# Chunk-carry expansion of an S5 layer folded into the output projection

**Trace summary.** How to read it: one execution, slowest core, us unless ns; L and a number is a source line. 1 busy time by engine, 2 the same in 40 slices (tenths; PEclk the granted TensorE clock), 3 DMA queues, 4 the chain that set the end, 5 groups by cost and what they waited for, 6 DMA issues and landing times.

```text
span 3501.9 us, 39229 instructions; the slowest of 8 cores (3475.5 to 3501.9 us)
## 1 busy us (share of the span) xinstructions
PE 2401.4 (69%) x11970; PEld 1163.8 (33%) x11970; DVE 1314.4 (38%) x2993; ACT 1017.8 (29%) x2057; POOL 158.5 (5%) x176
## 2 busy tenths in 40 slices
PE   2898899530355454545795657676547799889995
PEld 2343455210222222222242533232223334344542
DVE  1212121325677777876413123222303332211213
ACT  0211110311223232223421656666103511201103
POOL 0010110000000000000000210000000001000000
PEclk9998999765555555555798778888767999899995
DMA  7370752000000000001034950000141246436402
GB/s 137 61 90 14 94 69 38 13 4 2 2 1 0 2 1 2 1 1 19 12 103 52 112 55 1 1 1 1 36 89 20 29 62 76 58 45 80 68 8 102
DMA packets 224476, 136.62 MB, mean 39 GB/s; under 512 B 85584, under 2 KB 213264, under 8 KB 224272
## 3 DMA queue, kind: packets, MB, share of 16 engines
q0 software_dynamic: 196432, 103.29, 23.3%
q1 hardware_dynamic: 27840, 30.82, 2.8%
HBM read 217.40 MB, written 19.97 MB: 68 GB/s over the span
## 4 chain that ended last, share of the span: by engine, by line
PE 57%; DVE 14%; ACT 10%; DMA 9%; issue 8%; DVEq 1%; ACTq 0%; SPq 0%; POOL 0%; POOLq 0%
PE ps L414 56%; DVE arena L433 9%; ACT arena L427 7%; ACT arena L446 3%; DVE arena L430 2%; DVE arena L448 2%; PE ps L417 1%; DMA arena<-w_ffn_gu 1%; DMA arena<-ssm_log_dt 1%; DMA arena<-xp 1%; DMA yp<-arena 1%; DMA arena<-w_ffn_d 1%; DVEq L160 1%; DVE arena L438 1%; DMA arena<-w_ck 0%
## 5 line engine op out<-in xcount | busy, mean ns | idle before, releaser
L414 PE MATMUL ps<-arena 128*128 128x512 bf16 (+3 forms) x11244 | 2282.3, 365 | 808.9 <-ACT arena L427 248.0
L414 PEld LDWEIGHTS ps<-arena 128*128 128x128 bf16 (+1 forms) x11244 | 1072.5, 106 | 2018.1 <-issue 1158.4
L433 DVE SCALAR_TENSOR_TENSOR arena<-arena 128x256 f32<-128x256 f32 (+7 forms) x1279 | 563.2, 490 | 279.9 <-ACT arena L427 208.4
L430 DVE TENSOR_TENSOR arena<-ps,arena 128x512 bf16<-128x512 f32 (+3 forms) x368 | 219.1, 601 | 689.2 <-PE ps L414 545.9
L427 ACT ACTIVATE arena<-arena 128x512 bf16<-128x512 f32 (+10 forms) x563 | 304.6, 573 | 427.9 <-PE ps L414 207.3
L433 DVE SCALAR_TENSOR_TENSOR arena<-ps,arena 128x512 f32<-128x512 f32 (+3 forms) x336 | 180.9, 556 | 549.4 <-PE ps L414 514.3
L427 ACT ACTIVATE arena<-ps 128x512 bf16<-128x512 f32 (+4 forms) x334 | 170.4, 517 | 613.4 <-PE ps L414 604.6
L417 PE MATMUL ps<-arena 128*128 128x128 bf16 (+2 forms) x726 | 122.1, 333 | 287.3 <-DVE arena L448 154.1
L446 ACT ACTIVATE arena<-ps 128x512 f32<-128x512 f32 (+5 forms) x220 | 134.6, 615 | 593.3 <-PE ps L414 249.3
L446 ACT ACTIVATE arena<-arena 128x16 f32<-128x16 f32 (+7 forms) x404 | 151.6, 401 | 494.2 <-DVE arena L433 364.5
L427 ACT ACTIVATE arena<-ps,arena 128x128 bf16<-128x128 f32 (+3 forms) x523 | 249.6, 521 | 105.6 <-PE ps L414 86.3
(11 more groups left out here) (28 smaller groups left out, 104.4 us busy)
## 6 DMA issues: line engine op xcount, KB each, us to landing
arena<-w_ffn_gu POOLq DMA_DIRECT2D x88, 512.0 KB, 7.8
arena<-w_ffn_d POOLq DMA_DIRECT2D x8, 2816.0 KB, 21.3
arena<-xp SPq DMA_DIRECT2D x16, 512.0 KB, 3.6
arena<-ck POOLq DMA_DIRECT2D x16, 512.0 KB, 9.2
arena<-cv POOLq DMA_DIRECT2D x16, 512.0 KB, 7.6
yp<-arena SPq DMA_DIRECT2D x16, 512.0 KB, 2.7
arena<-w_in POOLq DMA_DIRECT2D x4, 1024.0 KB, 8.3
kp<-arena SPq DMA_DIRECT2D x16, 256.0 KB, 2.0
```

What stands on the lines that cost most here:

```text
L414: self.P.op("pe", lambda e: e.matmul(out, lhsT=lhsT, rhs=rhs, start=start, stop=stop, **kw), reads, writes)
L430: self.P.op(eng, lambda e: e.tensor_tensor(out=out, in0=in0, in1=in1, op=op), reads, writes)
L433: self.P.op("dve", lambda e: e.scalar_tensor_tensor(out=out, in0=in0, scalar=scalar, in1=in1, op0=op0, op1=op1), reads, writes)
```

**Starting point.**

- time, median of 2 runs: 3503.7 us (3502.24 to 3505.17)
- profiled execution: 3503.46 us, span of its slowest core 3501.9 us
- TensorE matmul busy: 2401.4 us, 69%
- VectorE busy: 1314.4 us, 38%
- ScalarE busy: 1017.8 us, 29%
- chain that ended last: PE 57%, DVE 14%, ACT 10%, DMA 9%, issue 8%

**Task.**

```python
def s5_mixer(u, h0_re, h0_im, a_re, a_im, log_dt, b_re, b_im, c_re, c_im, d_skip, w_glu, b_glu):
    lam = lax.complex(a_re, a_im)
    dt = jnp.exp(log_dt)[:, None]
    a_bar = jnp.exp(lam * dt)
    b_bar = ((a_bar - 1.0) / lam)[..., None] * lax.complex(b_re, b_im)
    ug = u.reshape(bsz, L, N_SSM_GROUPS, SSM_GROUP)          # 32 groups of 16 channels
    bu = jnp.einsum('gph,blgh->blgp', b_bar, ug)             # 64 complex states a group
    bu = bu.at[:, 0].add(a_bar * lax.complex(h0_re, h0_im))
    _, hs = lax.associative_scan(combine, (a_seq, bu), axis=1)   # h[t] = a_bar h[t-1] + bu[t]
    y = jnp.einsum('ghp,blgp->blgh', c, hs).real + d_skip.reshape(...) * ug
    y = jax.nn.gelu(y.reshape(bsz, L, D_SSM))
    y = y * jax.nn.sigmoid(y @ w_glu + b_glu)
    return y, hs[:, -1].real, hs[:, -1].imag
```

**Modification.** Instead of forming the full state at each step and then multiplying it by C, the carried state goes to the output directly. For each pair `emit_E` forms, for the eight steps, the matrices C times the power of a_bar (six VectorE operations over 8 x 128 columns, and the setup of C that `emit_y` had). `emit_local` forms only the local part of the states, which ScalarE copies to bf16 tiles `loc`; the two VectorE operations of each step are gone. `emit_y` then uses, for each step, four matmuls of 272 columns into one PSUM bank: C with the two local parts and E with the two carried states, and adds eight blocks of 272 to `yacc` where it added five blocks of up to 512. The carried state is now written in bf16, the last states are copied from the scan tiles, and the order of the calls is local part, scan, G of the next pair, E, output.

```diff
--- before.py
+++ after.py
@@ -1222,9 +1222,10 @@
             return t_.f32(PADP - shift, PADP - shift + n)
         def sc_s(t_, shift=0, n=8, c0=0):
             return self.raw(F32, 0, 128, t_.off + PADP + 256 + PADS - shift + c0, [[PADS + 8, 2], [1, n]])
-        hp = [A.alloc(T // 8, "s5hp%d" % i) for i in range(2)]
-        bur = A.alloc(T, "s5bur")
-        bui = A.alloc(T, "s5bui")
+        hpb = [A.alloc(T // 16, "s5hpb%d" % i) for i in range(2)]
+        loc = [A.alloc(T // 2, "s5loc%d" % i) for i in range(2)]
+        Et = [A.alloc(1024, "s5E%d" % i) for i in range(2)]
+        Etmp = [A.alloc(1024, "s5Et%d" % i) for i in range(2)]
         yacc = A.alloc(T, "s5yacc")
         self.ygT = FMat(A, 4, BF16, "ygT")
         outs = A.alloc(2 * 64, "s5outs")
@@ -1233,7 +1234,6 @@
         c_src = [W["ssm_c_re"], W["ssm_c_im"]]
         ev = 0
         NCH = T // 8
-        hb16 = [A.alloc(T // 2, "s5hb%d" % i) for i in range(2)]
         ccb = A.alloc(2 * 256, "s5ccb")
         evc = [0]
         fins = {}
@@ -1299,40 +1299,28 @@
                     col = fin[c].f32(PADP + 256 + s * (PADS + 8) + PADS - 1, PADP + 256 + s * (PADS + 8) + PADS)
                     self.cp(col, h0[:, 16 * s + pr:16 * s + pr + 1], sb_, [fin[c].b], eng="act")
             for ri in range(2):
-                self.cp(hp[ri].f32(0, 256), sc_p(fin[ri], 1), [fin[ri].b], [hp[ri].b], eng="act")
-                self.cp(hp[ri].f32(256, 272).rearrange("p (s c) -> p s c", c=8), sc_s(fin[ri], 1), [fin[ri].b],
-                        [hp[ri].b], eng="act")
-
-        def emit_exp(pr, mid_hook=None):
+                self.cp(hpb[ri].bf(0, 256), sc_p(fin[ri], 1), [fin[ri].b], [hpb[ri].b], eng="act")
+                self.cp(hpb[ri].bf(256, 272).rearrange("p (s c) -> p s c", c=8), sc_s(fin[ri], 1), [fin[ri].b],
+                        [hpb[ri].b], eng="act")
+                d0 = ri * 48 + pr * 3
+                self.cp(outs.f32(d0, d0 + 1), fin[ri].f32(PADP + 255, PADP + 256), [fin[ri].b], [outs.b], eng="act")
+                self.cp(outs.f32(d0 + 1, d0 + 3),
+                        self.raw(F32, 0, 128, fin[ri].off + PADP + 256 + PADS + 7, [[PADS + 8, 2]]),
+                        [fin[ri].b], [outs.b], eng="act")
+
+        def emit_local(pr):
             qd = pr // 4
             ub = [self.uD.bufs[qd]]
             usl = usl_(pr)
             for st in range(8):
-                kr = pk.f32(32 * (st + 1) + pr, 32 * (st + 1) + pr + 1)
-                ki = pk.f32(32 * (9 + st + 1) + pr, 32 * (9 + st + 1) + pr + 1)
-                nki = pk.f32(32 * (18 + st + 1) + pr, 32 * (18 + st + 1) + pr + 1)
                 for ri in range(2):
                     ptt, pttb = self.ps(evc[0] % 4)
                     evc[0] += 1
                     for s2 in range(st + 1):
                         self.mm(ptt[:, 0:NCH], wk_(pr, ri, st - s2), usl[s2], s2 == 0, s2 == st, [self.BBk.b] + ub, [pttb])
-                    hs = (bur, bui)[ri].f32(st * NCH, (st + 1) * NCH)
-                    hbt = (bur, bui)[ri]
-                    if ri == 0:
-                        self.stt(hs, hp[0].f32(0, NCH), kr, ptt[:, 0:NCH], ALU.mult, ALU.add, [hp[0].b, pttb] + pkb, [hbt.b])
-                        self.stt(hs, hp[1].f32(0, NCH), nki, hs, ALU.mult, ALU.add, [hp[1].b, hbt.b] + pkb, [hbt.b])
-                    else:
-                        self.stt(hs, hp[1].f32(0, NCH), kr, ptt[:, 0:NCH], ALU.mult, ALU.add, [hp[1].b, pttb] + pkb, [hbt.b])
-                        self.stt(hs, hp[0].f32(0, NCH), ki, hs, ALU.mult, ALU.add, [hp[0].b, hbt.b] + pkb, [hbt.b])
-                if st == 3 and mid_hook is not None:
-                    mid_hook()
-            for ri, src_t in enumerate((bur, bui)):
-                s_ap = self.raw(F32, 0, 128, src_t.off + 7 * NCH + 255, [[8, 3]])
-                d0 = ri * 48 + pr * 3
-                self.cp(outs.f32(d0, d0 + 3), s_ap, [src_t.b], [outs.b], eng="act")
-                self.cp(hb16[ri].bf(0, T), src_t.f32(0, T), [src_t.b], [hb16[ri].b], eng="act")
-
-        def emit_y(pr):
+                    self.cp(loc[ri].bf(st * NCH, (st + 1) * NCH), ptt[:, 0:NCH], [pttb], [loc[ri].b], eng="act")
+
+        def emit_E(pr):
             qd, q, half, sub, tix = geo(pr)
             if q == 0:
                 for ri in range(2):
@@ -1355,18 +1343,43 @@
                             else:
                                 self.ts(d_ap, s_ap, -1.0, None, ALU.mult, None, [pttb], [cc.b])
                 self.cp(ccb.bf(0, 1024), cc.f32(0, 1024), [cc.b], [ccb.b], eng="act")
-            for (c0, c1) in TB:
-                w = c1 - c0
+            E = Et[pr % 2]
+            c0b = self.raw(F32, 0, 128, cc.off + q * 128, [[0, 8], [1, 128]])
+            c1b = self.raw(F32, 0, 128, cc.off + 512 + q * 128, [[0, 8], [1, 128]])
+            krb = self.raw(F32, 0, 128, pk.off + 32 * 1 + pr, [[32, 8], [0, 128]])
+            kib = self.raw(F32, 0, 128, pk.off + 32 * 10 + pr, [[32, 8], [0, 128]])
+            t1 = Etmp[0].f32().rearrange("p (k n) -> p k n", n=128)
+            t2 = Etmp[1].f32().rearrange("p (k n) -> p k n", n=128)
+            er = E.bf(0, 1024).rearrange("p (k n) -> p k n", n=128)
+            ei = E.bf(1024, 2048).rearrange("p (k n) -> p k n", n=128)
+            rb_ = [cc.b] + pkb
+            tb = [Etmp[0].b, Etmp[1].b]
+            self.tt(t1, c0b, krb, ALU.mult, rb_, [Etmp[0].b])
+            self.tt(t2, c1b, kib, ALU.mult, rb_, [Etmp[1].b])
+            self.tt(er, t1, t2, ALU.add, tb, [E.b])
+            self.tt(t1, c1b, krb, ALU.mult, rb_ + [E.b], [Etmp[0].b])
+            self.tt(t2, c0b, kib, ALU.mult, rb_ + [E.b], [Etmp[1].b])
+            self.tt(ei, t1, t2, ALU.subtract, tb, [E.b])
+
+        def emit_y(pr):
+            qd, q, half, sub, tix = geo(pr)
+            E = Et[pr % 2]
+            for st in range(8):
                 ptt, pttb = self.ps(6 + evc[0] % 2)
                 evc[0] += 1
-                self.mm(ptt[:, 0:w], ccb.bf(q * 128, (q + 1) * 128), hb16[0].bf(c0, c1), True, False,
-                        [ccb.b, hb16[0].b], [pttb])
-                self.mm(ptt[:, 0:w], ccb.bf(512 + q * 128, 512 + (q + 1) * 128), hb16[1].bf(c0, c1), False, True,
-                        [ccb.b, hb16[1].b], [pttb])
+                sl = (st * NCH, (st + 1) * NCH)
+                self.mm(ptt[:, 0:NCH], ccb.bf(q * 128, (q + 1) * 128), loc[0].bf(*sl), True, False,
+                        [ccb.b, loc[0].b], [pttb])
+                self.mm(ptt[:, 0:NCH], ccb.bf(512 + q * 128, 512 + (q + 1) * 128), loc[1].bf(*sl), False, False,
+                        [ccb.b, loc[1].b], [pttb])
+                self.mm(ptt[:, 0:NCH], E.bf(st * 128, (st + 1) * 128), hpb[0].bf(0, NCH), False, False,
+                        [E.b, hpb[0].b], [pttb])
+                self.mm(ptt[:, 0:NCH], E.bf(1024 + st * 128, 1024 + (st + 1) * 128), hpb[1].bf(0, NCH), False, True,
+                        [E.b, hpb[1].b], [pttb])
                 if q == 0:
-                    self.cp(yacc.f32(c0, c1), ptt[:, 0:w], [pttb], [yacc.b])
+                    self.cp(yacc.f32(*sl), ptt[:, 0:NCH], [pttb], [yacc.b])
                 else:
-                    self.tt(yacc.f32(c0, c1), ptt[:, 0:w], yacc.f32(c0, c1), ALU.add, [pttb, yacc.b], [yacc.b])
+                    self.tt(yacc.f32(*sl), ptt[:, 0:NCH], yacc.f32(*sl), ALU.add, [pttb, yacc.b], [yacc.b])
             if q == 3:
                 for (c0, c1) in TB:
                     self.stt(yacc.f32(c0, c1), self.uD.bf(qd * T + c0, qd * T + c1), dcol.f32(qd, qd + 1),
@@ -1377,14 +1390,14 @@
                              self.ygT.bufs(qd, 0, T))
 
         emit_G(0)
-        emit_scan(0)
         for pr in range(NP):
-            nxt = pr + 1 if pr + 1 < NP else None
-            emit_exp(pr, (lambda n=nxt: emit_G(n)) if nxt is not None else None)
-            if nxt is not None:
-                emit_scan(nxt)
+            emit_local(pr)
+            emit_scan(pr)
+            if pr + 1 < NP:
+                emit_G(pr + 1)
+            emit_E(pr)
             emit_y(pr)
-        for t_ in scan + hp + hb16:
+        for t_ in scan + hpb + loc + Et + Etmp:
             t_.free()
         ptt, pttb = self.ps(0)
         ostt = A.alloc(128, "s5ostg")
@@ -1406,7 +1419,7 @@
             for wch in range(3):
                 k = ri * 3 + wch
                 P.dma("sp", dsts[ri][wch], ost2.f32(k * 128, (k + 1) * 128)[0:16, :], reads=[ost2.b])
-        for t_ in [ccb, bur, bui, yacc, outs, crw, cc, ostt, ost2, dcol, pw, npw, sp_, pk, self.BBk]:
+        for t_ in [ccb, yacc, outs, crw, cc, ostt, ost2, dcol, pw, npw, sp_, pk, self.BBk]:
             t_.free()
         self.uD.free()
         self.yssT = FMat(A, 4, BF16, "yssT")
```

**Estimate beforehand.** A chain through TensorE, ScalarE and VectorE was to bound each pair at about 47 us: 75 us more over 16 pairs, with joins about +85 us, 3590; the clock returns about 25, giving 3565 us, range 3440 to 3620.

**Effect.** Change in run time: -1.1%.

The changed kernel takes 0.9891 of the time of the kernel before, 95% interval 0.9866 to 0.9916: about 38 us less. The profiled execution took 3458.09 us, with a span of 3456.5 us on its slowest core (3501.9 us before).

A forecast was written before the change was run, and what follows sets the result against it.

The forecast's parts named there:

- A new chain: In the pair loop, ScalarE drains 72 local matmuls before the scan's small copies, for which VectorE's fifth scan step waits.
- The size of that chain: Per pair at 232 ns a matmul: about 47 us, 4.7 more than before, 75 us over 16 pairs.
- The first copies and four scan steps: Part of the pair's chain: four scan steps at 2.1 us and ScalarE's first small copies, together 9.4 us.
- the sum at the low clock: Whole kernel before any clock gain: longer chain plus Gelu delay at joins, about +85 us, 3590 us.
- The clock: TensorE's clock rises late in the 27 us stretch of output, local pass and G, giving back about 25 us.
- The case named as the other side: Clock rises already in the output matmuls, halving them and the local pass: 10 us less a pair, near 3430; faster 0.20.
- The joins: Between groups of four pairs, eight Gelus of 12 us stand ahead of the local drains: 6 us more at three joins.

**Why the prediction was wrong.**

The prediction was about 60 us slower (3565 us, range 3440 to 3620); the kernel became about 38 us faster, by a ratio of 0.9891. The time lies inside the range, the direction was wrong.

**The main cause of the outcome.** The change pays because its output matmuls raise TensorE's clock. The 32 output matmuls of a pair, on all 128 rows and back to back, start at a granted clock of 0.50 (1.2 GHz) and end at 1.00 (2.4 GHz). The 72 matmuls of the local pass (`emit_local`) and the 16 of the next pair's G (the chunk inputs) behind them then run at 124 ns each instead of 229: 120 matmuls in 17 us. ScalarE has copied the local part out of PSUM before the scan needs ScalarE, and a pair inside a group of four takes 37.0 us where it took 42.5. The proof: with the same 32 output matmuls on 64 rows, and nothing else changed, the clock stayed at 0.50, the 120 matmuls took 26.4 us and a pair 44.5 us, and the median core of the first die took 3533 us, against 3445 us with 128 rows and 3484 us before the change. The raised clock is thus worth some 88 us, and the rest of the change, VectorE's relief included, costs some 49 us at the low clock.

Point by point:

- *A new chain: output, local pass, its copies on ScalarE, second half of the scan, then E (C times the powers of a_bar).* Right as a mechanism, at the clock that was assumed. In the run at the low clock the scan's fifth step waited 7.03 us for ScalarE, as the prediction had it. In the changed kernel it waits 0.41 us.
- *The size of that chain.* Too long by 2.8 us: its terms add up to 47.3 us a pair, and a pair took 44.5 on the mean at the low clock. The largest error is the local pass, put at 17.6 us. Its 72 matmuls at the 232 ns that the prediction used make 16.7, and in one pair of that run (44.1 us) it took 15.7 us from the last output sum to ScalarE's first small copy. The first copies and four scan steps took 8.7 us for 9.4, E 7.5 for 7.8; only the output was longer, 7.5 for 7.1. Over sixteen pairs 2.8 us make some 45 us. Without them the sum at the low clock would have been about +40 us (85 - 45), and the first die of the run at the low clock shows +49 us (3533 us against 3484 us).
- *The clock.* This step failed. The prediction saw that one stretch of 27 us would arise, let the clock rise halfway through it or later, and counted 25 us for it. Its ground was a burst of 76 matmuls on 64 rows in the kernel before, which took 15.70 us, 207 ns each, and was read as a clock that rises late. That reading was wrong: the granted clock of this burst is 0.50 from end to end. Bursts of 17.5 and 15.7 us alternate from pair to pair, all at 0.50. In the shorter ones the next pair's G works on the other 64 rows, and in the trace eight of the 76 matmuls start 8 to 36 ns after the one before, that is, side by side with it. What did raise the clock stood just ahead of this burst, a dense run of output matmuls on 128 rows, behind which three matmuls took 0.51 us instead of 0.84 (kernel before, core 5; the last line is the burst's window with the granted clock):

```profile
1115.74 0.84 PE L414 MATMUL ps<-arena 64*128 64x272 bf16 x3 [3.84 <-DVE arena L433]
...
1163.85 4.98 PE L414 MATMUL ps<-arena 128*128 128x512 bf16 x16 [25.46 <-ACT arena L446]
1169.49 0.51 PE L414 MATMUL ps<-arena 64*128 64x272 bf16 x3 [0.66 <-DVE arena L433]
...
1171.94:1187.64 15.70, 15.70 (x76) 9.60 (x76) 12.22 (x33) 1.61 (x6) 0.00 (x0) 0.50 0.00 0
```

- *What the clock gave in its place.* In the new stretch the full-row matmuls come first; the clock rose within some 6 us of them, ahead of the local pass, and was worth 7.5 us a pair (44.5 against 37.0), some 90 us over the 12 steps inside groups of four, where 25 us had been counted; the median cores of the first die differ by 88 us (3533 against 3445). The case named as the other side (the clock rises already in the output matmuls, 10 us less a pair) is the one that occurred, with 7.5 us for 10: once the local pass is shorter than the scan's first half, the scan sets the pair. That the prediction counted on a rise at all was in part luck, since its ground was the misread burst.
- *The joins (from one group of four pairs to the next, with the Gelus).* The 6 us a join were too small. Beyond an inner pair, a join took 12.3 us before and 29.0 us after, 16.7 us more. The prediction counted the Gelus ahead of ScalarE's copies, but not that TensorE, idle for 16 to 17 us behind them, comes back at the low clock: 82 matmuls in 18.7 us. With that wait filled by 140 matmuls that nobody reads, the 82 took 9.8 us and a join 59.8 us instead of 66.0. So 6.2 of the 16.7 us are the clock; the other 10.5 stand against the 6 that were counted.
- *The edges.* Left out: before the change the first scan stood alone ahead of the loop. The start gained 23.6 us, and from the last output but one to the end of the loop 11.2 us were lost.

The Trainium skill, on the page "TensorE: Matmul & The Clock Gate", section "What's actually happening", says that the low rate is the default and that activity releases the throttle. The trace agrees for matmuls on 128 rows, with 0.50 and then 1.00 in one stretch; it differs for matmuls on 64 rows, 120 of which ran for 26.4 us with one wait of 0.24 us and released nothing, and here the measurement decides. The Trainium skill's section "HAM oscillation — how this bites in real kernels", on the same page, describes a loop whose idle waits make each block of matmuls start at the low rate. The trace agrees: the 82 matmuls behind the Gelu wait took 229 ns each, and 120 ns each when it was filled.

What stays open is whether the raised clock, held through the whole expansion, would have helped the kernel before. With its output matmuls issued twice the clock rose, fell again inside the expansion, and the kernel took 1.0107 of its time (1.0040 to 1.0174). VectorE's waits for TensorE in two expansions of the kernel before, 2.6 and 1.0 us, are an estimate of what a fully raised clock could have given there. Open is also why 64 rows do not raise the clock; the runs show that they do not.

**What to carry to other kernels.**

Where matmul bursts alternate with waits, read the granted clock of the stage and ask what a change puts at the head of each burst: here a dense run on all 128 rows ahead of 64-row matmuls made those almost twice as fast (124 ns against 229), and taking half of that run away left the clock low and made the kernel 63 to 71 us slower. Take the clock from the granted clock of the burst itself and not from a mean time per matmul: 207 ns looked like a clock that had risen, and was the low level with some matmuls side by side. Cost a reordered loop at both clock levels before summing, since the level decides which engine ends the chain. A wait at a join costs itself and then the clock of the next burst, so price both.

**What the runs showed of the hardware that was not expected.**

- Dense stretches of 64-row matmuls left the clock at 0.50 for 18.7 us (82 matmuls after the Gelu wait) and for 26.4 us (120 with the output on 64 rows); with 32 matmuls on 128 rows at the head of the same stretch it rose within about 6 us (2.7 to 6.1 us, on four cores of the changed kernel), and the 64-row matmuls behind them stayed at the high level to the end of the stretch. With 16 on 128 rows at the head it did not rise.
- A matmul on half of the rows is no shorter: at the low level 22 started in 4.83 us both on 64 rows and on 128. The local pass gives up half of the array and gains no time by it, except where matmuls on the two halves run side by side: eight such in a burst of 76 made it 15.7 us instead of 17.5.
- In the kernel before with its output issued twice, the raised clock was lost again inside the expansion, where TensorE waits 0.5 to 0.7 us between short 64-row groups: 76 matmuls took 17.49 us right behind two groups of three at 0.51 us.
